# A hybrid attention, pooling and expert block: the first norm's factor moves into the turning matmul

**Trace summary.** One profiled execution on the slowest core, in us unless ns is written; L12 is line 12 of the kernel. 1 busy time (PEld: TensorE's weight loads), 2 busy tenths in 40 slices (PEclk: granted clock), 3 DMA queues, 4 the chain that ended last, 5 costly groups with the idle time before them and its releaser, 6 DMA issues.

```text
span 662.9 us, 9516 instructions
## 1 busy us (share of the span) xinstructions
PE 607.7 (92%) x3442; PEld 415.0 (63%) x3442; DVE 283.1 (43%) x626; ACT 193.9 (29%) x351; POOL 89.1 (13%) x138
## 2 busy tenths in 40 slices
PE   2799999999999999989999978999999988878886
PEld 1785888876767677668888865554555544444442
DVE  3523334267665666667744265232222222222116
ACT  4532432314444434454445231111111101101110
POOL 3100000000000000000000002342334322222200
PEclk9599999999999999989999998998999988888888
DMA  6794550001523254302089985999999999999966
GB/s 237 156 247 145 193 209 0 1 14 52 95 63 96 63 96 145 108 32 95 20 295 412 408 288 185 368 405 406 406 407 407 408 408 407 407 409 406 402 245 247
DMA packets 63598, 155.68 MB, mean 235 GB/s; under 512 B 12868, under 2 KB 25668, under 8 KB 63568
## 3 DMA queue, kind: packets, MB, share of 16 engines
q1 hardware_dynamic: 58032, 144.98, 60.4%
q0 software_dynamic: 4960, 8.23, 3.4%
q10 hardware_dynamic: 576, 2.10, 0.8%
HBM read 147.04 MB, written 16.27 MB: 246 GB/s over the span
## 4 chain that ended last, share of the span: by engine, by line
PE 66%; DMA 17%; SPq 5%; DVE 4%; issue 4%; ACT 3%; POOL 1%; POOLq 0%; DVEq 0%; ACTq 0%
PE ps L1413 40%; DMA w<-in_w 8%; DMA xg<-hn_rows,ixg 7%; PE ps L1751 5%; PE ps L1781 4%; SPq L503 4%; PE ps L1589 3%; PE ps L1517 2%; DMA wf<-in_w_in 2%; PE ps L1533 2%; PE ps L1734 2%; PE ps L1472 1%; SPq L506 1%; PE ps L1644 1%; ACT probs L799 1%
## 5 line engine op out<-in xcount | busy, mean ns | idle before, releaser
L1751 PE MATMUL ps<-w,xT 128*64 128x256 f32 x1024 | 127.0, 399 | 19.6 <-DMA w<-in_w 18.0
L1751 PEld LDWEIGHTS ps<-w,xT 128*64 128x64 f32 x1024 | 77.6, 142 | 75.7 <-issue 36.4
L952 ACT ACTIVATE ye<-ps 128x512 f32<-128x512 f32 x30 | 17.9, 597 | 156.4 <-PE ps L1781 156.4
L1781 PE MATMUL ps<-w2s,hhT 128*64 128x512 f32 x240 | 59.6, 619 | 0.0
L1327 DVE SCALAR_TENSOR_TENSOR hh<-ps,gcol,ex 128x128 f32<-128x128 f32 x32 | 11.2, 351 | 105.7 <-ACT ex L943 105.7
L633 POOL DMA_INDIRECT y_rows<-ye,ixs x30 | 30.8, 1026 | 24.7 <-POOL ixs L630 24.7
L620 POOL DMA_INDIRECT xg<-hn_rows,ixg x29 | 30.3, 1046 | 22.9 <-POOL ixg L617 22.9
L1330 DVE COPY hhT<-ps 128x128 f32<-128x128 f32 x32 | 9.3, 292 | 53.9 <-PE ps L1771 52.8
L1312 DVE TENSOR_TENSOR xT<-ps,gain_x 128x512 f32<-128x512 f32 x32 | 22.1, 692 | 16.4 <-PE ps L1734 16.2
L799 ACT ACTIVATE probs<-sc,nmx 128x144 f32<-128x144 f32 (+3 forms) x32 | 18.1, 568 | 36.0 <-DVE nmx L1104 36.0
L1781 PEld LDWEIGHTS ps<-w2s,hhT 128*64 128x64 f32 x240 | 14.8, 137 | 21.9 <-issue 18.8
(11 more groups left out here) (300 smaller groups left out, 1186.0 us busy)
## 6 DMA issues: line engine op xcount, KB each, us to landing
w<-in_w SPq DMA_DIRECT2D x128, 512.0 KB, 15.5
w2s<-in_w SPq DMA_DIRECT2D x32, 1024.0 KB, 18.0
land_b<-in_w_in SPq DMA_DIRECT2D x4, 2048.0 KB, 19.7
land_s<-in_w_in SPq DMA_DIRECT2D x8, 1024.0 KB, 10.3
y_rows<-zero_rows SPq DMA_DIRECT2D x8, 512.0 KB, 6.7
land_e<-in_w_out SPq DMA_DIRECT2D x2, 2048.0 KB, 8.9
yfin<-y_rows SPq DMA_DIRECT2D x8, 512.0 KB, 7.3
nfb<-nf_rows SPq DMA_DIRECT2D x4, 528.0 KB, 4.2
```

The source lines that it names most:

```text
L952: act.activation(ye[s % ROWS][:, :], ps[6 + b][:, :], ACT.Copy).then_inc(y_ev, 1)
L1751: last = mm(ps[2 + b][CAP * fh:CAP * (fh + 1), 0:2 * P].rearrange("p (w f) -> p w f", w=2), held, w13[s][:, :, h, k:k + P], start=c == 0 a ...
L1781: last = mm(ps[6 + b][CAP * dh:CAP * (dh + 1), :], hhT[b][:, CAP * j:CAP * (j + 1)], w2s[s][:, j, 512 * dh:512 * (dh + 1)], start=j == 0, ...
```

**Old kernel.**

| | us |
|---|---|
| time, median of 3 runs (lowest, highest) | 665.65 (665.41, 667.05) |
| the profiled execution: time / its span | 664.73 / 662.9 |
| TensorE busy in the span | 607.7 (92%) |
| ScalarE begins with squares of tile 0 / 1 / 2 / 3 / meta | 4.25 / 5.48 / 9.96 / 11.55 / 12.73 |
| VectorE begins to write normed tile 0 (released by the load of `cst`) | 8.76 |
| `wf` load: issued / landed | 4.11 / 16.60 |
| SyncE issues small loads | 8.35 to 23.71 |
| SyncE issues the last three `land_b` loads | 23.75 to 33.82 |
| first product with `wf` begins | 25.11 |
| first pass over `land_b[0]` | 33.7 to 56.1 |
| a load of `land_b` (2 MB), median from issue to landing | 19.7 |

**Task.**

```python
h = concatenate([meta_tokens, x])                     # 16 + 512 rows of 1024
hn = h * rsqrt(mean(h * h, -1) + 1e-6) * norm_mix_g
proj = hn @ w_in                                      # q, k, v, forget gates, pool input, branch gates
...                                                   # forgetting attention, multi-scale pooling, gates
h = h + merged @ w_out
hn = rmsnorm(h, norm_ffn_g)
h = h + hierarchical_moe(hn, ...)                     # 4 groups x 8 experts, top 2 of one group
return h[:, N_META:]
```

**Change tried.** VectorE multiplies each frame tile by the norm weights as it lands (`xs`) and builds a diagonal matrix from the identity and the rows' norm factors (`by_rstd`, 128x128); a plain float32 matmul of `xs` with it turns and scales at once, in place of the transpose. ScalarE no longer scales the last tile and the meta rows, and GpSimd no longer multiplies them or makes `wf_lo`; `wf` is split in its 8 used columns only, after the sixth bank. Eight matmuls of the identity with itself run ahead of the first tile. Of the loads, the meta rows go first, then tile 0, the identity alone (`cst[:, 0:128]`), the weights of the norm, and tiles 1 to 3; the second `land_b` load goes ahead of the small loads, and the rest of `cst` is now one of these.

```diff
@@ -200,9 +200,10 @@
     xin = sb("xin", [P, NT, D], 27)
     gain_mix = sb("gain_mix", [P, D], 43)
     meta_in = sb("meta_in", [META, D], 116)
-    junk = sb("junk", [P, D], 124)
-    last_x = sb("last_x", [P, D], 128)
-    meta_x = sb("meta_x", [META, D], 132)
+    xs = sb("xs", [P, NT, D], 120)
+    junk = sb("junk", [P, D], 136)
+    meta_x = sb("meta_x", [META, D], 140)
+    by_rstd = sb("by_rstd", [P, NT + 1, P], 148)
     band = sb("band", [P, 3, NB, P], 27)
     mixT = sb("mixT", [P, NB, SEQ], 33)
     wpool = sb("wpool", [P, NB, P], 41)
@@ -214,7 +215,7 @@
     fa = sb("fa", [HEADS, L], 45.25)
     fsum = sb("fsum", [HEADS, L], 47.5)
 
-    wf = sb("wf", [P, KD, P], 202)
+    wf = sb("wf", [P, KD, HEADS], 202)
     wf_hi = sb("wf_hi", [P, KD, P], 194, F32R)
     wf_lo = sb("wf_lo", [P, KD, P], 198, F32R)
     qn = sb("qn", [P, NT, P], 27)
@@ -331,7 +332,7 @@
         return nc.alloc_semaphore(name)
 
     ld_x = [sem(f"ld_x{i}") for i in range(NT + 1)]
-    ld_first = sem("ld_first")
+    ld_first, ld_const = sem("ld_first"), sem("ld_const")
     zeroed, ld_wf = sem("zeroed"), sem("ld_wf")
     ld_small = sem("ld_small")
     ld_b = [sem(f"ld_b{c}") for c in range(4)]
@@ -353,7 +354,7 @@
     sq_sum = sem("sq_sum")
     var_ok = sem("var_ok")
     rs_est = sem("rs_est")
-    rstd_ok, gained, hn_ok_a = (sem(n) for n in ("rstd_ok", "gained", "hn_ok_a"))
+    gained = sem("gained")
     hn_ok = sem("hn_ok")
     tp_done = sem("tp_done")
     hi_ok = sem("hi_ok")
@@ -407,7 +408,8 @@
     def bc(ap, shape):
         return ap.to_broadcast(shape)
 
-    N_SMALL = 12
+    N_SMALL = 13
+    FIRST = P
     OUT0 = 4 * NT
     LOGIT_BANK = (4, 4, 5, 5)
     OUT_BANK = ((4, 0), (5, 1), (6, 2), (7, 3))
@@ -421,18 +423,19 @@
 
         @block.sync
         def _(sp):
-            for i in range(2):
+            sp.dma_start(meta_in[:, :], meta_tokens).then_inc(ld_x[NT], 16)
+            sp.dma_start(xin[:, 0, :], frames[0]).then_inc(ld_x[0], 16)
+            sp.dma_start(cst[:, 0:FIRST], consts[:, 0:FIRST]).then_inc(ld_const, 16)
+            sp.dma_start(gain_mix[:, :], norm_mix_g.to_broadcast([P, D])).then_inc(ld_first, 16)
+            for i in range(1, NT):
                 sp.dma_start(xin[:, i, :], frames[i]).then_inc(ld_x[i], 16)
-            sp.dma_start(gain_mix[:, :], norm_mix_g.to_broadcast([P, D])).then_inc(ld_first, 16)
-            sp.dma_start(cst[:, :], consts).then_inc(ld_first, 16)
-            for i in range(2, NT):
-                sp.dma_start(xin[:, i, :], frames[i]).then_inc(ld_x[i], 16)
-            sp.dma_start(meta_in[:, :], meta_tokens).then_inc(ld_x[NT], 16)
-            sp.wait_ge(zeroed, 1)
             with nc.allow_non_contiguous_dma(reason="small weights, once"):
-                sp.dma_start(wf[:, :, 0:HEADS], win[:, :, F_OFF:F_OFF + HEADS]).then_inc(ld_wf, 16)
+                sp.dma_start(wf[:, :, :], win[:, :, F_OFF:F_OFF + HEADS]).then_inc(ld_wf, 16)
                 sp.dma_start(land_b[0][:, :, :], win[:, :, COLUMNS[ORDER[0]]:COLUMNS[ORDER[0]] + 512]).then_inc(ld_b[0], 16)
+                off = COLUMNS[ORDER[1]]
+                sp.dma_start(land_b[1][:, :, :], win[:, :, off:off + 512]).then_inc(ld_b[1], 16)
                 small_loads = (
+                    (cst[:, FIRST:], consts[:, FIRST:]),
                     (bias_f[:, :], b_forget.rearrange("a h -> h a")),
                     (gain_q[0:DH, :], q_norm_g.rearrange("a d -> d a")),
                     (gain_q[DH:P, :], q_norm_g.rearrange("a d -> d a")),
@@ -449,7 +452,7 @@
                 assert len(small_loads) == N_SMALL
                 for dst, src in small_loads:
                     sp.dma_start(dst, src).then_inc(ld_small, 16)
-            for c in range(1, 4):
+            for c in range(2, 4):
                 off = COLUMNS[ORDER[c]]
                 sp.dma_start(land_b[c][:, :, :], win[:, :, off:off + 512]).then_inc(ld_b[c], 16)
 
@@ -576,17 +579,9 @@
 
         @block.gpsimd
         def _(pool):
-            pool.memset(wf[:, :, :], 0.0).then_inc(zeroed, 1)
-
-            pool.wait_ge(ld_first, 32)
-            pool.wait_ge(ld_x[NT - 1], 16)
-            pool.tensor_tensor(last_x[:, :], xin[:, NT - 1, :], gain_mix[:, :], ALU.mult).then_inc(gained, 1)
-            pool.wait_ge(ld_x[NT], 16)
-            pool.tensor_tensor(meta_x[:, :], meta_in[:, :], gain_mix[0:META, :], ALU.mult).then_inc(gained, 1)
-
-            pool.wait_ge(wf_h, 1)
-            pool.tensor_tensor(wf_lo[:, :, :], wf[:, :, :], wf_hi[:, :, :].bitcast(F32), ALU.subtract).then_inc(wf_l, 1)
-
+            for part in (wf_hi, wf_lo):
+                last = pool.memset(part[:, :, :].bitcast(F32), 0.0)
+            last.then_inc(zeroed, 1)
 
             pool.wait_ge(mov_lo, 8)
             pool.memset(zero_rows[:, :], 0.0).then_inc(zeroed, 1)
@@ -711,29 +706,25 @@
 
             act.wait_ge(var_ok, 1)
             load_table(ACT.Sqrt)
+            squares(meta_in[:, :], ss[0:META, NT:NT + 1], ld_x[NT], True)
             squares(xin[:, 0, :], ss[:, 0:1], ld_x[0], True)
             squares(xin[:, 1, :], ss[:, 1:2], ld_x[1], False)
             act.wait_ge(var_ok, 2)
             estimate(rstd[:, 0:2], nw1[:, 0:2])
             for i in range(2, NT):
-                squares(xin[:, i, :], ss[:, i:i + 1], ld_x[i], True)
-            squares(meta_in[:, :], ss[0:META, NT:NT + 1], ld_x[NT], False)
+                squares(xin[:, i, :], ss[:, i:i + 1], ld_x[i], i < NT - 1)
             act.wait_ge(var_ok, 3)
             estimate(rstd[:, 2:], nw1[:, 2:])
-            act.wait_ge(ld_wf, 16)
-            act.activation(wf_hi[:, :, :], wf[:, :, :], ACT.Copy).then_inc(wf_h, 1)
 
             for n in range(2 * NT):
                 i, half = n // 2, n % 2
-                if n == 4:
-                    act.wait_ge(rstd_ok, 1)
-                    act.wait_ge(gained, 2)
-                    act.activation(last_x[:, :], last_x[:, :], ACT.Copy, scale=rstd[:, NT - 1:NT]).then_inc(hn_ok_a, 1)
-                    act.activation(meta_x[:, :], meta_x[:, :], ACT.Copy,
-                                   scale=rstd[0:META, NT:NT + 1]).then_inc(hn_ok_a, 1)
                 act.wait_ge(tp_done, n + 1)
                 act.activation(hnT[0][:, 4 * half:4 * half + 4, META + P * i:META + P * (i + 1)],
                                ps[n][:, :].rearrange("p (k t) -> p k t", k=4), ACT.Copy).then_inc(hi_ok, 1)
+                if n == 5:
+                    act.wait_ge(ld_wf, 16)
+                    act.wait_ge(zeroed, 1)
+                    act.activation(wf_hi[:, :, 0:HEADS], wf[:, :, :], ACT.Copy).then_inc(wf_h, 1)
             act.wait_ge(tp_done, 2 * NT + 1)
             act.activation(hnT[0][:, :, 0:META], ps[0][:, 0:KD * META].rearrange("p (k t) -> p k t", k=KD),
                            ACT.Copy).then_inc(hi_ok, 1)
@@ -992,24 +983,35 @@
             dve.memset(bias_rt[:, NG:NE], -3e38)
             dve.memset(ss[:, :], 1.0).then_inc(var_ok, 1)
             link(dve.memset(ssh[:, :, :, :], 1.0))
+            def by_gain(i):
+                dve.wait_ge(ld_x[i], 16)
+                tt(xs[:, i, :], xin[:, i, :], gain_mix[:, :], ALU.mult)
+
+            dve.wait_ge(ld_first, 16)
+            by_gain(0)
+            by_gain(1)
             for g, cols in enumerate((slice(0, 2), slice(2, NT + 1))):
                 dve.wait_ge(sq_sum, g + 1)
                 ts(nw1[:, cols], ss[:, cols], 1.0 / D, EPS, ALU.mult, ALU.add).then_inc(var_ok, 1)
                 dve.wait_ge(rs_est, g + 1)
                 refine(rstd[:, cols], nw1[:, cols], nw3[:, cols])
                 if g == 0:
-                    dve.wait_ge(ld_first, 32)
-                else:
-
-                    dve.sem_inc(rstd_ok, 1)
-                for i in (0, 1) if g == 0 else (2,):
-                    stt(xin[:, i, :], xin[:, i, :], rstd[:, i:i + 1], gain_mix[:, :], ALU.mult, ALU.mult).then_inc(hn_ok, 1)
+                    dve.wait_ge(ld_const, 16)
+                for i in (0, 1) if g == 0 else (2, 3, NT):
+                    ts(by_rstd[:, i, :], ident, rstd[:, i:i + 1], None, ALU.mult).then_inc(hn_ok, 1)
+                if g == 0:
+                    by_gain(2)
+                    by_gain(3)
+            tt(meta_x[:, :], meta_in[:, :], gain_mix[0:META, :], ALU.mult).then_inc(gained, 1)
             for n in range(2 * NT):
                 i, half = n // 2, n % 2
                 at = (slice(None), slice(4 * half, 4 * half + 4), slice(META + P * i, META + P * (i + 1)))
                 dve.wait_ge(hi_ok, n + 1)
                 tt(hnT[1][at], ps[n][:, :].rearrange("p (k t) -> p k t", k=4), hnT[0][at].bitcast(F32),
                    ALU.subtract).then_inc(lo_ok, 1)
+                if n == 5:
+                    dve.wait_ge(wf_h, 1)
+                    tt(wf_lo[:, :, 0:HEADS], wf[:, :, :], wf_hi[:, :, 0:HEADS].bitcast(F32), ALU.subtract).then_inc(wf_l, 1)
             dve.wait_ge(hi_ok, 2 * NT + 1)
             mps = ps[0][:, 0:KD * META].rearrange("p (k t) -> p k t", k=KD)
```

(18 more changed lines are left out.)

**After the run.** Change in run time: -0.35%.

The changed kernel takes 663.15 us (median of 12 runs, 660.05 to 665.81) against 665.37 us for the kernel before (12 runs, 663.52 to 667.40). The ratio is 0.9965 with a 95% interval of 0.995 to 0.998, so 2.2 us were gained, a little more than 0.3%. The profiled execution took 662.02 us, with a span of 660.2 us against 662.9.

The account below looks back on a forecast made before the run. TensorE was taken to set the pace, hardly pausing from 25.11 us until 80 us, so early gains should reach the end. An earlier start (2.9 us) and the clock (2.7) make 5.6 us, less 0.4: 660.4 us, range 657.3 to 664.2.

Parts of the forecast that it names:

- two gains of 2.9 and 2.7 us less 0.4 us: First stage: gate products begin 2.9 us earlier and save 2.7 us at full clock; 0.4 us returns through column loads.
- 27 matmuls at 0.10 us, or 2.7 us: Gate products: 27 ran at half clock, 0.22 us against 0.12 us each; a TensorE warm from turning saves 2.7 us.
- The step that failed: Turning stage: first diagonals at 10.5 us, TensorE sets the pace, gate products begin near 22.2 us, 2.9 us earlier.
- A second step: Meta products: 0.4 us given back, as the last column loads must land 5.6 us sooner, behind 0.1 us of idle time.
- The strongest rival: First pass: late small loads starve TensorE through VectorE; 8 us of waits end at 668 us; slower by over 0.3%: 0.04.

**Why the prediction missed.**

The forecast was 660.4 us, 5.2 us below before, in two gains of 2.9 and 2.7 us less 0.4 us. The time of 663.15 us lay within its range of 657.3 to 664.2 us, and the direction was right, but the gain was 2.2 us, less than half of the forecast.

**The main cause of the gain that came is TensorE's clock in the gate products, and it could pass on only because the fourth column load also landed sooner.** Before, the gate products began at 25.11 us with the granted clock at 0.50 (1.2 GHz), behind transposes with gaps between them, and took 8.61 us. Now TensorE turns tiles and meta rows without a gap from 13.4 to 24.1 us; the clock rises near 16.3 us and the gate products begin at 24.95 us at 1.00 (2.4 GHz) and take 5.90 us. That is 2.71 us; 27 matmuls at 0.10 us, or 2.7 us, had been forecast. Two other kernels show the same cost from the other side: where the clock fell back as they began, with transposes in place of the plain matmuls and with tile 1 loaded sooner, they took 7.46 and 7.47 us. With this, TensorE was through the first pass and ready for the meta rows' products at 53.23 us instead of 56.13. But these wait for the fourth load of columns of `w_in`, which had landed at 56.1 us before. It now landed at 53.6 us, and so 2.56 us were left at the meta products (53.67 us against 56.23), and still at 287 us. With the load at its old time nearly all of the clock's gain would have been a wait. That the new order, with the second column load ahead of the small loads, brought the fourth forward was not tried alone. It fits the profiles: the load landed at 56.1 and 57.0 us in the two kernels with the old order, and at 53.4 to 54.9 us in the five with the new one.

**The step that failed: the gate products begin 2.9 us earlier, near 22.2 us, because the first diagonals are ready at 10.5 us and TensorE sets the pace from there.** They began 0.16 us earlier, at 24.95 us. The miss of 2.75 us lies in the start: the turning began 2.9 us later than forecast, at 13.42 us, then took 8.8 us where 9.8 had been forecast, and from its end to the gate products it was 2.8 us in place of 1.9.
- The first diagonals came at 13.1 us. Two loads now land later: tile 1, issued fifth instead of second, released ScalarE at 10.47 us (before, its squares began at 5.48), and the norm weights released VectorE at 9.19 us for two multiplications that the old kernel did not have there. Each alone held the variance of the first two tiles until 11.6 us. With tile 1 loaded ahead of the norm weights its squares ended at 7.28 us, and yet VectorE came to them only at 10.52 us, behind these multiplications; the first gate product came at 23.23 us.
- From there on TensorE did set the pace, but only just. It worked without a gap until 24.06 us, and VectorE waited 0.50 us for the last of its work. Yet VectorE, too, was busy for 14.31 of the 15.76 us from 9.19 to 24.95 us. It has the multiplications of all five tiles, of which two were GpSimd's before, the five diagonals and the low part of the forget weights, besides its splits. With cheaper transposes TensorE was done with the tiles at 19.5 us in place of 22.2, and the gate products still began at 24.40 us, after a wait of 3.98 us for VectorE. The forecast never summed VectorE's column.

So the dearer turning was priced right (0.43 us each at half clock, 0.22 at full), and all but 0.55 us of what it costs was hidden behind VectorE.

**A second step was too small, and came out right by luck.** The forecast gave back 0.4 us because the column loads had to land sooner, and took the later loads to be released by TensorE's progress. TensorE waited 0.44 us for the fourth column load, where it had 0.1 us of idle time before. But it came there 2.9 us earlier than before, and not 5.6 as forecast. SyncE issued this load at 33.3 us in the order of its program, whatever TensorE did. In a kernel with tile 1 loaded sooner and the clock held up, TensorE was there near 51.7 us, stood 1.78 us, and began the meta products at 53.49 us. Had the first step come true, TensorE would by the same landing have stood about 3 us (an estimate: 56.13 less 5.6 is 50.5 us, and the load landed at 53.6), and the time would have been about the one measured. Only when the column loads went ahead of eleven small loads did the meta products begin at 52.38 us without a wait. That kernel took 658.66 us, ratio 0.991 (0.988 to 0.994) to the kernel before: a gain of the size that had been forecast, but only with these further edits, and only 3.9 us of it are there at the meta products.

The small loads cost more than their size. In the kernel before, the DMA engines were busy all the time from 25 to 26 us (share 1.08) and moved only 11 GB/s: 1922 of the 1955 packets in it were of 4 bytes. From 8 to 9 us, with tiles and columns under way, they moved 418 GB/s at a share of 1.04. The forget weights, 32 KB in pieces of 32 bytes, took 11.3 us to land in the changed kernel and the identity's 64 KB 3.3 us, but the former had more loads ahead of them. The Trainium skill, "DMA: Bandwidth & Descriptors", section "Bandwidth", says that transfers under 64 KB are dominated by their descriptors; the stretch of 11 GB/s agrees.

**The strongest rival did not come true.** It had the small loads starve TensorE through VectorE, which waits for them before the third quarter of the first pass, for up to 8 us. VectorE did wait 6.6 us for them, until 34.3 us, but TensorE had two quarters of the pass prepared and did not stop.

**From 287 us on** the distance of 2.57 us was not exactly kept (2.7 us at the end in the profiles, 2.2 us in the medians). Between lay a stretch in which before's clock was granted at 0.96 and the changed kernel's at 1.00, and more waits for expert weights, 21.4 us against 18.0. Whether the change has a part in these was not tested.

**What to carry to other kernels.**

When work moves from one engine to another, sum the column of every engine in the stretch, from its first input to the wait that ends it; here VectorE's multiplications set when the turning could begin at the earliest, and behind that the two columns ended 0.5 us apart, so that halving TensorE's part gave 0.55 us. Before counting a gain in an early stage, look at when the loads that the next stage needs land, and not only at the wait: it was 0.1 us here, and without a load that landed 2.5 us sooner the whole gain would have become a wait. A cheaper instruction can cost time where it leaves TensorE idle just ahead of long products: the transposes saved 2.6 us of turning, of which 0.55 us reached the gate products, and these then took 1.6 us longer at the lower clock.

**What the runs showed of the hardware.**

- Three small operations of VectorE stood until a GpSimd operation beside them had ended. In the kernel before, one on three columns, which took 0.16 us elsewhere, ran from 14.56 to 16.29 us, and GpSimd's multiplication of the meta rows from 13.93 to 16.27 us; with matmuls put in the gap it happened twice, for 1.75 and 2.22 us. Not every operation stood: a reciprocal beside the same multiplication took 0.18 us. The Trainium skill, "SBUF — State Buffer", section "Terms", says that the two engines contend for a shared port pair, which one holds for its full instruction while the loser "fully blocks". The three long rows agree, and with GpSimd out of the stage no such row is left.
- Transposes and the clock: with transposes in place of the plain matmuls, the first 16 took 3.67 us (0.23 each) and the next 16 took 1.97 us (0.12 each), so the clock rose while TensorE did nothing but transposes. Ahead of them it had stood idle for 4.9 us, and ahead of that it had run the eight matmuls of the identity. The Trainium skill, "TensorE: Matmul & The Clock Gate", section "Part 4: PE-mode transpose", says that the full clock does not engage for transposes, as they don't count as busy in the same way. These two rows disagree, and the measurement decides. Yet in the kernel before with matmuls in its gap, 16 transposes from 20.99 to 24.66 us all ran at half clock, and the clock rose only at 30.0 us, behind 3.5 us of gate products; that run agrees with the sentence. What tells the two cases apart stays open.
- In the changed kernel the granted clock reads 1.00 in the first 12 us, while plain matmuls of 128 columns took 0.43 us each from 5.0 to 8.8 us and 0.22 us later. Without these eight matmuls it reads 1.00 throughout, while the turning ran at 0.43 us a matmul from 13.3 to 18.0 us. Until the first change in it, that column can't be relied on; the durations can.
